# A projection's half product done whole in one attention step instead of in two halves in two steps

## The edit

The filler is now given out in odd steps 5 to 15 alone, and there both parts are issued one after the other: 24 matmuls in an odd step, none in an even one, and none in step 0 of the next pair. A half product is finished one step earlier than before, and so is its eviction issued.

```diff
 def filler_even(t):
 
     pair, x = (t - 5) // NSTEP + 1, (t - 5) % NSTEP
-    if t >= 5 and pair < PAIRS and x < 12:
-        return pair, x // 2, x % 2
+    if t >= 5 and pair < PAIRS and x < 12 and x % 2 == 0:
+        return pair, x // 2, 1
     return None
 
@@
                 if step in (2, 3) and 0 <= pair < PAIRS:
                     turn_v(0, pair, step - 2)
                 if filler_even(t):
-                    even_product(*filler_even(t))
+                    for part in range(2):
+                        even_product(*filler_even(t)[0:2], part)
```

## The computation

```python
def even_mixer(h, w_in, rpb, w_out, t5_table):
    proj = h @ w_in
    ...                      # split into qa, ka, va (heads 0-7) and qb, kb, vb (heads 8-15)
    oa = dilated_mixture(qa, ka, va, t5_table)
    ob = neighbourhood_attention(qb, kb, vb, rpb)
    o = jnp.concatenate([oa.reshape(B, S, -1), ob.reshape(B, S, -1)], axis=-1)
    return o @ w_out
```

## The kernel as it stood

| | before |
|---|---|
| median of 3 runs (lowest to highest) | 2993.61 us (2991.28 to 2997.61) |
| profiled execution | 2991.81 us |
| its span | 2989.8 us |
| TensorE busy (PE) | 2723.7 us, 91% |
| VectorE busy (DVE) | 1759.9 us, 59% |
| ScalarE busy (ACT) | 928.3 us, 31% |
| GpSimd busy (POOL) | 1429.5 us, 48% |

### Profiler output for the unedited kernel

One profiled execution on the slowest core, in us unless ns is written; L12 is line 12 of the kernel. 1 busy time (PEld: TensorE's weight loads), 2 busy tenths in 40 slices (PEclk: granted clock), 3 DMA queues, 4 the chain that ended last, 5 costly groups with the idle time before them and its releaser, 6 DMA issues. The chain is left out here.

```text
span 2989.8 us, 41024 instructions
## 1 busy us (share of the span) xinstructions
PE 2723.7 (91%) x13460; PEld 2253.6 (75%) x13460; DVE 1759.9 (59%) x2793; ACT 928.3 (31%) x1702; POOL 1429.5 (48%) x1334
## 2 busy tenths in 40 slices
PE   6899999979599999999984999999794999999996
PEld 4788887767378888888763888888683888888885
DVE  5556655552765655555545777777628555556555
ACT  3455544451210110011123666667403110001101
POOL 2333334343656665566521333333446665566554
PEclk9999999989799999999997999999897999999998
DMA  4433333323011121111123334333410111111211
GB/s 139 117 91 97 76 83 91 82 80 121 21 43 53 46 63 49 46 53 56 56 66 92 89 97 112 97 96 78 147 43 21 57 53 59 42 56 42 67 39 71
DMA packets 246339, 215.91 MB, mean 72 GB/s; under 512 B 43833, under 2 KB 212145, under 8 KB 245521
## 3 DMA queue, kind: packets, MB, share of 16 engines
q1 hardware_dynamic: 244551, 200.30, 24.5%
q10 hardware_dynamic: 1667, 14.07, 1.2%
HBM read 145.64 MB, written 17.04 MB: 54 GB/s over the span
## 5 line engine op out<-in xcount | busy, mean ns | idle before, releaser
L670 POOL TENSOR_SCALAR xT<-xT,rden 128x1024 f32<-128x1024 f32 (+2 forms) x256 | 282.4, 1103 | 707.1 <-DVE rden L1516 707.1
L694 POOL TENSOR_TENSOR ring<-block_t,ring 128x512 fp32r<-128x512 f32 x304 | 399.8, 1315 | 24.4
L1524 DVE TENSOR_TENSOR pt<-psD,pt 128x512 fp32r<-128x512 f32 (+2 forms) x512 | 303.3, 634 | 157.2 <-ACT pt L1216 156.9
L1678 DVE TENSOR_TENSOR xT<-psD,xT 128x512 f32<-128x512 f32 x352 | 240.9, 690 | 202.7 <-PE psD L1027 202.7
L692 POOL CAST ring<-block_t 128x512 fp32r<-128x512 f32 x304 | 206.6, 680 | 303.6 <-PE psD L1027 138.2
L995 PE MATMUL psS<-times_r,ring 128*128 128x512 f32 x840 | 328.2, 391 | 1.6 <-POOL ring L694 1.6
L996 PE MATMUL psS<-times_r,ring 128*128 128x512 f32 x840 | 327.7, 390 | 0.0
L997 PE MATMUL psS<-times_r,ring 128*128 128x512 f32 x840 | 327.3, 390 | 0.0
L1216 ACT ACTIVATE pt<-psD 128x512 fp32r<-128x512 f32 (+2 forms) x512 | 258.3, 557 | 189.6 <-PE psD L873 188.6
L1025 PE MATMUL psD<-act,ring 128*128 128x512 f32 x704 | 280.1, 398 | 12.8 <-DVE act L1650 6.6
L1508 DVE CUSTOM_DVE_ANT_0 xT<-psS,xT 128x1024 f32<-128x1024 f32 (+2 forms) x256 | 287.5, 1123 | 3.2 <-PE psS L860 2.7
(11 more groups left out here) (203 smaller groups left out, 5053.1 us busy)
## 6 DMA issues: line engine op xcount, KB each, us to landing
block_t<-in_w_gate SPq DMA_DIRECT2D x88, 256.0 KB, 2.9
block_t<-in_w_up SPq DMA_DIRECT2D x88, 256.0 KB, 3.3
block_t<-in_w_down SPq DMA_DIRECT2D x88, 256.0 KB, 3.0
kq<-split_x SPq DMA_DIRECT2D x130, 128.0 KB, 2.4
kq<-row SPq DMA_DIRECT2D x126, 128.0 KB, 2.4
xT<-rel_c SPq DMA_DIRECT2D x16, 960.0 KB, 5.6
stage<-in_w_even SPq DMA_DIRECT2D x24, 512.0 KB, 4.2
heads<-o_out SPq DMA_DIRECT2D x128, 64.0 KB, 2.1
```

The source lines that it names most:

```text
L670: pool.tensor_scalar(s, s, rden[:, t % 4:t % 4 + 1], 1.0, ALU.mult, ALU.mult).then_inc(S["normed"], 1)
L694: pool.tensor_tensor(lo, src, hi.bitcast(F32), ALU.subtract).then_inc(S["ws"], 1)
L1524: ve.tensor_tensor(PT[:, 1, j0:j1, t % 3, :], blocks(psT[b][:, 0:(j1 - j0) * P]), PT[:, 0, j0:j1, t % 3, :].bitcast(F32), ALU.subtract).th ...
```

## Measured

About level: a run takes 0.36% less time than it did.

The changed kernel took 2983.84 us (median of 6 runs, 2981.62 to 2986.62) against 2994.55 us (median of 6, 2991.28 to 2997.61): a ratio of 0.9964, 95% interval 0.9951 to 0.9977, so 10.7 us faster, with 6.9 to 14.7 us in the interval. The profiled execution took 2983.94 us (span 2981.6), 7.9 us less than the profiled one of before.

What follows compares the result with a forecast made beforehand. TensorE was taken to bound the first attention layer. Terms: -4.5 us for stops, +1 for short even steps, +1 for step 0, sum -2.5, up to 2 more from refilling: 2993.6 to about 2990 us, range 2984 to 2996.

Steps and rivals of the forecast that it cites:

- TensorE sets the pace: First attention layer: TensorE 98.79% busy in heads 0 to 7, same matmuls reordered, so only its stops can change.
- over 4 us of own work: Wide steps of heads 0 to 7: each has over 4 us of TensorE work and gets no new stop.
- the stops for the bank: Narrow steps, heads 8 to 15: waits for ps_p to be emptied, about twelve places, should go: -4.5 us.
- the refilling: TensorE's pipeline after each stop: up to 2 us more gain, beside the sum of -2.5 us.
- short even steps: The 18 narrowest even steps: next transposes may wait some 0.1 us for low parts, estimated at 1 us in all.
- the emptied step 0: Step 0 without filler, three pairs: one more step bound by the chain from transposes to low parts, some 1 us.
- The fear itself: Every short even step makes the next transposes wait 1.0 us: 18 us against 4.5 saved, 3007 us; slower by over 0.2%: 0.10.

## Review

### Why the prediction was wrong, and where the gain came from

The main cause of the gain is that TensorE no longer stands for the PSUM bank ps_p in heads 8 to 15. In the old order a half product began one step after the one before had ended, behind transposes and scores alone, 1.14 us of work, while the copy by ScalarE and the subtraction by VectorE that empty the bank need about 1.5 us. This happened in twelve places, four for each of three pairs, and cost 0.61 to 0.65 us in each. A kernel that kept the old order, but let the next half product follow the copy in place of the subtraction (which then read the copy, so that low parts of q and k were left out), was 7.2 us faster than before (ratio 0.9977, 0.9968 to 0.9986), and in its trace exactly these twelve stops were gone: 12 x 0.62 = 7.4 us.

- **That TensorE sets the pace and does the same work in another order** was right. In heads 0 to 7 nothing was forecast, and nearly nothing came: 317.57 to 316.54 us. What came there is 0.04 us for each two parts of 12 matmuls that became one of 24 (2.73 + 2.76 us to 5.45 us). The forecast gave the even steps there over 4 us of own work; they have 3.71 us, which still was enough that no new stop came.
- **That the stops for the bank are worth 4.5 us** was the step that failed. The mechanism and the number of places were right; the term was mis-sized, 4.5 us where 7.4 us were lost. It was taken from the idle column, 0.37 us a place, and a remark gave up to 2 us for the refilling, outside the terms of the sum. By the starts of the matmuls, which are what the step costs, a stop took 0.62 us; in the step looked at most closely 0.53 us between transposes and first matmul (1.67 against 1.14 us), and 0.08 us in the twelve matmuls behind. The idle column counts from the modelled end of the last score, and a matmul shown with 0.39 us is followed by the next after 0.23 us; the difference is lost and not shown. The Trainium skill, "Perfetto Trace Analysis", section "Tensor Engine Instruction (MATMUL, LD_WEIGHTS)", says that TensorE's end times are estimated and not observed; the trace agrees, with 0.37 us shown for 0.62 us lost.
- **That short even steps would cost 1 us and the emptied step 0 another 1 us** failed too. Neither came: after the change each narrow even step takes 2.09 to 2.56 us from transposes to transposes, which is its own work, and the waits for low parts stay at 10.5 us in 23 places (10.4 in 22). The forecast had the next transposes wait for both low-part operations (2.2 us against 2.09 us); the first bank of them asks only for the first. The fear itself was sound: with the whole half products in the even steps, so that the odd ones had nothing to cover the chain, the kernel took 3015.65 us, 31.8 us more than with them in the odd ones. The step after the emptied step 0 became shorter by 0.2 us (1.68 to 1.46), since the copy of the last half product no longer stands in it.
- **The time**, 2990 us with 2984 to 2996 us, missed at its lower end: 2983.84 us. The gain was about three times the one forecast, 10.7 us against 3.6 us. In the attention of the first trace of each kernel the account closes: 7.4 us for the stops, 1.7 us for the joining (42 joins of 0.04), 0.7 us for the three steps behind step 0; back go 1.5 us for one more fall of the clock and 0.7 us in heads 14 and 15. That is 7.6 us, and 587.34 - 579.68 = 7.7 us was measured. In heads 14 and 15 nothing of the filler runs, and why they took 60.3 to 60.5 us in three executions of before, and 61.1 and 62.5 us in two after, stays open.
- **What the account does not hold** is the rest of the 10.7 us, which lies outside the attention. Between three traced executions of before and two of the change the means differ by 11.6 us: 6.8 us in the attention, 2.4 us before it and 2.4 us behind it, from the output projection to the end (2312.7, 2313.6 and 2316.9 us before, 2312.7 and 2311.4 us after). The 2.4 us before it go with eight matmuls at 29 us, long before anything that the change touches: where TensorE's clock was at its lower level for them, the scores came 2.7 to 2.8 us later. That was so in two of the three executions of before and in none of the two of the change; the two other kernels with joined halves had the quick start in their traces, the one that kept the halves apart had not. These are too few to decide: whether the new order makes the quick start and the quick rest likelier, or chance did, stays open.

That joining the halves does not keep the gain by itself was seen from the other side: with the half products joined but evicted one step later the kernel took 3002.37 us, 18.5 us more than the changed one and slower than before by a ratio of 1.0021 (1.0012 to 1.003), with TensorE standing 11.5 us for the bank by the idle column. This does not size the stops of before, since 9.6 us of it fell in four places where VectorE builds a bias table before it comes to the bank. The Trainium skill, "Perfetto Trace Analysis", section "Matmuls", advises independent groups of matmuls to rotate through different PSUM banks, so that emptying one overlaps the next group; here one bank was kept and the same overlap came from a whole step put between two uses of it.

### What to carry to other kernels

Where several products share one accumulation bank, lay the work that needs it no closer together than copy, subtraction and their signals take, and put other matmuls of the same engine between; look also at what stands ahead of the eviction on the engine that makes it. Cost a stop of TensorE by the starts of the matmuls around it, against the same step without the stop, and not by the idle column. Before work is taken out of a step, see what chain that step was covering, and which part of the result its next user really asks for.

### What the runs showed of the hardware beside this

- **TensorE's clock fell at pair starts, at one pair in one execution and at another in the next.** At the start of a pair in heads 8 to 15 TensorE waits for k, q and v in short turns (the step that waits for v's low parts takes 5.13 us). In the first steps behind it the granted clock stood at 1.00 in some executions and went to its lower level, 1.2 of 2.4 GHz, in others (0.66 in the mean of 550 to 555 us after), at 1.2 to 1.6 us each. The kernel before showed it at heads 8 in one execution, at heads 10 in the next and at heads 12 in the third; the changed kernel showed it at heads 8 and at heads 12 in both of its executions.
- **Eight equal matmuls at 29 us took 587 ns or 1,056 ns, from one execution to the next, by TensorE's clock.** They make the bias table for layer 1. In the quick execution of the kernel before they start 0.43 us apart and in the slow ones 0.85 us apart, near the two to one of the clock's levels. The trace's entries of the granted clock begin in the quick one with the upper level at 30.2 us, where the matmuls go from 961 to 587 ns; in a slow one (2995.67 us) the first entry, of the upper level too, comes at 44.0 us, behind all eight. The column of the granted clock shows 1.00 from 30 to 36 us in the slow one: where no entry stands yet, it is not to be trusted. The Trainium skill, "TensorE: Matmul & The Clock Gate", section "What's actually happening", says that the number of slow matmuls at a kernel's start varies from run to run of one kernel; the traces agree, with one of the eight slow in the quick execution and all eight in the other two.
- **A subtraction of VectorE was slower where it read SBUF alone beside a subtraction of GpSimd.** In the kernel in which the copy frees the bank, VectorE's 28 subtractions of pairs 1 to 7 have both operands in SBUF. In 24 of them GpSimd stood idle, and they took 691 to 693 ns. The other four, all of q's first half, began while GpSimd's subtraction that splits weights ran; they took 1,486 to 1,772 ns and ended 0.54 to 0.56 us behind it. Before, with one operand in PSUM, the same four ran beside the same work of GpSimd and took 690 to 692 ns. The first row is before, the second the kernel in which the copy frees the bank (min/median/max in ns):

```profile
L1549 DVE SCALAR_TENSOR_TENSOR split_x<-psD,split_x x7: 690/691/692, 134.4 to 587.5; 128x512 fp32r<-128x512 f32 x7
```

```profile
L1550 DVE SCALAR_TENSOR_TENSOR split_x<-split_x x7: 692/1486/1772, 137.0 to 585.0; 128x512 fp32r<-128x512 f32 x7
```

  The Trainium skill, "SBUF — State Buffer", section "Who interferes with whom", says that an instruction of VectorE with two SBUF inputs contends with one of GpSimd that reads SBUF; the rows agree. TensorE did not wait for the slower subtraction.
